# Feature-major x and mem, k/v projected first, and matmuls on zeros before own x lands

## What was changed

x and mem come feature-major from the host, with the gain as one more column, so TensorE no longer turns them. Own x (68 tokens, with a copy by rows for the residual after the conv weights) and far x (124 tokens) are two tiles. VectorE multiplies the gain in; the high and low part of mem are made block by block straight from the loaded tile. Squares are taken on ScalarE, summed over the eight blocks by VectorE and over the partitions by a one-column matmul with -0.5. k/v comes first on TensorE, in two half pieces, then mk in four, then q, then mv; the small tables are loaded later. Ahead of k/v TensorE multiplies six 128x256 tiles of zeros. The scores stand between the two token tiles of the second mv piece.

```diff
-Q_PIECES = 4
+Q_PIECES, MK_PIECES, KV_PIECES = 4, 4, 2
+IDLE_MATMULS = 6
-TILES = ((0, P), (P, TK))
+TILES = ((0, TC), (TC, TK))
...
 (SP, the order of loads)
-            sp.dma_start(x_t[:, :], x_in[0:P, :]).then_inc(x_loaded, 16)
+            sp.dma_start(own_raw.rearrange("p a c -> p (a c)"), x_own_in).then_inc(own_cols_loaded, 16)
+            for k in range(KV_PIECES):
+                load(("kv", "piece", k), w_kv[0][:, k * KD // KV_PIECES * 2 * KV:(k + 1) * KD // KV_PIECES * 2 * KV])
+            sp.dma_start(far_raw.rearrange("p a c -> p (a c)"), x_far_in).then_inc(far_cols_loaded, 16)
+            for half in range(2):
+                load_mem_cols(half)
+                for k in range(MK_PIECES // 2):
+                    load_mk(half * MK_PIECES // 2 + k)
             for k in range(Q_PIECES):
                 load(("q", "piece", k), ...)
-                if k == 0:
-                    sp.dma_start(x_far, x_in[P:TK, :]).then_inc(x_far_loaded, 16)
-            sp.dma_start(mem_t, mem_in).then_inc(mem_loaded, 16)
-            load_all(("kv",), w_kv, 1)
-            load_all(("mk",), w_mk)
             load_all(("mv",), w_mv)
             load_all(("mq",), w_mq)
             for n in range(3):
                 load_all(("conv", n), w_conv[2 * n:2 * n + 2])
+            sp.dma_start(x_t[:, :], x_in).then_inc(x_loaded, 16)
...
 (PE)
+            pe.wait_ge(idle_ready, 1)
+            for _ in range(IDLE_MATMULS):
+                nc.tensor.matmul(bank[7][:, 0:2 * P], idle[:, 0:P], idle, start=True, stop=True)
+            pe.wait_ge(own_gained, 1)
+            ps = bank_for(("kv",))
+            for t, (h_f, (a, b)) in enumerate(zip((own_f, far_f), TILES)):
+                if t == 1:
+                    pe.wait_ge(far_gained, 1)
+                for part in range(KV_PIECES):
+                    w = whole_piece(("kv", "piece", part))
+                    for k in range(count):
+                        last = nc.tensor.matmul(ps[0:b - a, ...], h_f[:, kk, :], w[...], ...)
+            for t, (a, b) in enumerate(TILES):
+                pe.wait_ge(x_summed, t + 1)
+                last = nc.tensor.matmul(sums_bank[0:b - a, t:t + 1], x_sums[:, a:b], minus_half, start=True, stop=True)
+            for part in range(MK_PIECES):
+                pe.wait_ge(mem_split, (part + 1) * KD // MK_PIECES)
+                project_memory("mk", part)
+                if part == 1:
+                    ... # relvec
+            project_whole(("q",), own_f[:, :, 0:T], parts=range(2), of=Q_PIECES)
+            ... # mem_sum: four one-column matmuls
+            project_whole(("q",), own_f[:, :, 0:T], parts=range(2, Q_PIECES), of=Q_PIECES)
+            project_memory("mv", 0)
-            for n in range(2):
-                turn_input(n, x_t[:, n * COLS:(n + 1) * COLS])
-            project_whole(("q",), own_f, parts=range(Q_PIECES // 2), of=Q_PIECES)
-            ... # relvec
-            turn_input(2, x_far)
-            project_whole(("q",), own_f, parts=range(Q_PIECES // 2, Q_PIECES), of=Q_PIECES)
-            for n in range(4):
-                turn_input(3 + n, mem_t[:, n // 2, n % 2 * COLS:(n % 2 + 1) * COLS])
-            ... # k/v, turn q, mk
             pe.wait_ge(k_normed, 1)
             ... # kT
-            project_memory("mv", 0, mv_banks)
+            turn(("q",))
-            ... # scores
-            project_memory("mv", 1, mv_banks)
+            project_memory("mv", 1, between=scores)
...
 (ACT)
+            act_.wait_ge(own_cols_loaded, 16)
+            nc.scalar.activation(own_squares, own_x, ACT.Square).then_inc(x_squared, 1)
+            act_.wait_ge(own_gained, 1)
+            nc.scalar.activation(h_hi[:, :, 0:TC], own_f, ACT.Copy).then_inc(own_hi_ready, 1)
+            act_.wait_ge(far_cols_loaded, 16)
+            nc.scalar.activation(far_squares, far_raw, ACT.Square).then_inc(x_squared, 1)
+            for half in range(2):
+                take_mem_hi(half)      # four activations, scale = gain column
+                if half == 0:
+                    act_.dma_start(rel_sb, rel_in).then_inc(rel_loaded, 16)
+                    act_.dma_start(params[:, :], tables_in).then_inc(tables_loaded, 16)
+                    act_.dma_start(rows[:, :], rows_in).then_inc(rows_loaded, 16)
+                for k in range(MK_PIECES // 2):
+                    split_to("mk", "piece", half * MK_PIECES // 2 + k)
+                if half == 0:
+                    act_.wait_ge(far_gained, 1)
+                    act_.wait_ge(x_summed, 2)
+                nc.scalar.activation(mem_squares[half], mem_cols[:, half * KP:(half + 1) * KP, 0:MEM], ACT.Square)\
+                    .then_inc(mem_squared, 1)
...
 (DVE)
+            def sum_squares(src, dst, made):
+                nc.vector.tensor_reduce(out=dst, in_=src.rearrange("p a c -> p c a"), op=ALU.add, axis=AX.X).then_inc(made, 1)
+            dve.wait_ge(own_cols_loaded, 16)
+            nc.vector.tensor_tensor(own_f, own_x, gain_mix.broadcast_to([P, KD, TC]), ALU.mult).then_inc(own_gained, 1)
+            dve.wait_ge(far_cols_loaded, 16)
+            nc.vector.tensor_tensor(far_f, far_raw, gain_mix.broadcast_to([P, KD, FAR]), ALU.mult).then_inc(far_gained, 1)
+            ... # sums of squares of own and far x
+            for half in range(2):
+                take_mem_lo(half)      # four scalar_tensor_tensor
+                for k in range(MK_PIECES // 2):
+                    split_to("mk", "piece", half * MK_PIECES // 2 + k)
+                ... # after half 0: h_lo, mean of x
+            for half in range(2):
+                dve.wait_ge(mem_squared, half + 1)
+                sum_squares(mem_squares[half], mem_sums[half], mem_summed)
```

More of the change, by code:

```diff
@@ L103, in raw @@
             piece(*key, "piece", k, finishes=[("raw", key)] if k == of - 1 else ())
-    for n in range(2):
[L106 to L120, removed]
+    BANKED.extend([("kv",), ("sums",), ("mk", 0), ("mk", 1)])
+    for k in range(KV_PIECES):
+        piece("kv", "piece", k, finishes=[("kv",)] if k == KV_PIECES - 1 else ())
+    signal(("x_sum",))
+    for k in range(MK_PIECES):
+        piece("mk", "piece", k, finishes=[("mk", 0), ("mk", 1)] if k == MK_PIECES - 1 else ())
+        if k == 1:
+            result("relvec")
+    raw("q", parts=range(2), of=Q_PIECES)
+    signal(("mem_sum",))
+    raw("q", parts=range(2, Q_PIECES), of=Q_PIECES)
+    BANKED.extend([("kT",), ("q",), ("mv", 0), ("mv", 1)])
     piece("mv", "piece", 0)
+    signal(("kT",))
+    signal(("q",))
     for pair in range(GQA // 2):
@@ L291, in trunk @@
         rel_window = attention[0:T, attention_width - QB * TC - 2 * QB * T - NH * TK:][:, 0:FLIP]
-        junk = cut(D, back=attention_width - QB * TC - 2 * QB * T - NH * TK)
+        sums = mv_t.rearrange("p a c -> p (a c)")
+        x_sums, mem_sums = sums[:, 0:TK], [sums[:, (1 + half) * MEM:(2 + half) * MEM] for half in range(2)]
         rel_row = cut(REL, parts=NH, back=attention_width - QB * TC - 2 * QB * T - 2 * NH * TK)
         rel_sb = cut(NH + REL, parts=BUCKETS)
-        gain_slots = [mv_t[:, 0, :], mv_t[:, 1, :], cut(COLS, back=attention_width - QB * TC - 2 * QB * T)]
         cut(0, back=attention_width - QB * TC - 2 * QB * T)
@@ L344, in trunk @@
             GAINED.append(("gain_ffn", m_f[:, at_b, :], m_hi[:, at_b, :], m_lo[:, at_b, :], at_b))
-        X_INPUTS, MEM_INPUTS, FFN_INPUTS = (0, 1, 2), (3, 4, 5, 6), (7, 8)
         w_loaded = [sem(f"w_loaded{s}") for s in range(STAGE_SLOTS)]
         hi_ready, lo_dve = sem("hi_ready"), sem("lo_dve")
-        x_loaded, x_far_loaded, mem_loaded = sem("x_loaded"), sem("x_far_loaded"), sem("mem_loaded")
+        x_loaded = sem("x_loaded")
+        x_squared, x_summed = sem("x_squared"), sem("x_summed")
+        mem_squared, mem_summed = sem("mem_squared"), sem("mem_summed")
+        own_cols_loaded, far_cols_loaded = sem("own_cols_loaded"), sem("far_cols_loaded")
+        mem_cols_loaded = [sem(f"mem_cols_loaded{half}") for half in range(2)]
+        own_gained, far_gained = sem("own_gained"), sem("far_gained")
+        mem_hi_made, mem_split = sem("mem_hi_made"), sem("mem_split")
         tables_loaded, rows_loaded, rel_loaded = sem("tables_loaded"), sem("rows_loaded"), sem("rel_loaded")
@@ L406, in load_all, with load_mem_cols, load_mk @@
                     load((*key, "piece", k), src[k])
-            sp.dma_start(x_t[:, :], x_in[0:P, :]).then_inc(x_loaded, 16)
+            def load_mem_cols(half):
+                sp.dma_start(mem_cols[:, half * KP:(half + 1) * KP, :].rearrange("p a c -> p (a c)"), mem_cols_in[half])\
+                    .then_inc(mem_cols_loaded[half], 16)
+            def load_mk(k):
+                at_k = k * KD // MK_PIECES
+                load(("mk", "piece", k), w_mk[at_k // KP][:, at_k % KP * COLS:(at_k % KP + KD // MK_PIECES) * COLS])
+            sp.dma_start(own_raw.rearrange("p a c -> p (a c)"), x_own_in).then_inc(own_cols_loaded, 16)
+            for k in range(KV_PIECES):
```

(137 more changed lines are left out.)

151 lines of the change are left out of this document (58 added, 93 removed).

## The computation

```python
h = rms_norm(x, norm_mix)              # mean of squares over 1024 features
b_c, c_c, x_c, q, k, v, mq, g = split(einsum("bsd,de->bse", h, w_in))
q = rms_norm(q per head, q_norm); k = rms_norm(k per head, k_norm)
a = sliding_window_attention(q, k, v, rel_bias, sinks)
mh = rms_norm(mem, norm_mem)           # mem: 256 tokens x 1024
mk, mv = split(einsum("bmd,de->bme", mh, w_mem_kv))
...                                    # conv branch, memory attention, gates
x = x + merged @ w_o
x = x + (silu(gt) * val) @ w_down      # after rms_norm, w_up and a causal conv
```

## Where the time went without the edit

| | before |
|---|---|
| time, median of 3 | 253.61 us (253.61 to 255.32) |
| profiled execution, its time | 255.47 us |
| its span, slowest core | 253.2 us |
| spans of the 8 cores | 249.8 to 253.2 us |
| PE busy | 234.2 us (92%) |
| DVE busy | 207.4 us (82%) |
| ACT busy | 180.6 us (71%) |
| moved by DMA | 76.76 MB, mean 303 GB/s |

### Its profile

One profiled execution on the slowest core, in us unless ns is written; L12 is line 12 of the kernel. 1 busy time (PEld: TensorE's weight loads), 2 busy tenths in 40 slices (PEclk: granted clock), 3 DMA queues, 4 the chain that ended last, 5 costly groups with the idle time before them and its releaser, 6 DMA issues.

```text
span 253.2 us, 3010 instructions; the slowest of 8 cores (249.8 to 253.2 us)
## 1 busy us (share of the span) xinstructions
PE 234.2 (92%) x1080; PEld 145.2 (57%) x1080; DVE 207.4 (82%) x219; ACT 180.6 (71%) x254; POOL 52.1 (21%) x44
## 2 busy tenths in 40 slices
PE   1698999999999999799999999799999999997793
PEld 1236687776665566466666664266666666685550
DVE  0316779895899999988859948999999999999934
ACT  4204765949969989678578768569999999998200
POOL 0010310002012000000000000120556667777210
PEclk9999999999999999799999999999999999999999
DMA  7999999999999999769999999999999999999301
GB/s 189 242 373 326 344 303 339 352 325 331 351 342 331 331 349 335 234 220 316 312 321 335 336 342 343 334 386 325 322 334 349 346 331 346 334 311 337 105 0 41
DMA packets 12296, 76.76 MB, mean 303 GB/s; under 512 B 1422, under 2 KB 1784, under 8 KB 3834
## 3 DMA queue, kind: packets, MB, share of 16 engines
q1 hardware_dynamic: 11760, 75.44, 89.7%
q10 hardware_dynamic: 522, 1.14, 1.6%
HBM read 76.04 MB, written 0.27 MB: 301 GB/s over the span
## 4 chain that ended last, share of the span: by engine, by line
PE 45%; DVE 40%; DMA 7%; issue 2%; ACT 1%; SPq 1%; POOL 1%
DVE stage_lo L990 30%; PE bank L469 12%; PE bank L471 12%; PE bank L470 12%; DMA stage<-w_kv_dram 7%; DVE taps L1270 3%; PE bank L553 3%; PE bank L506 2%; PE bank L695 2%; DVE taps L1273 2%; DVE up_t L1276 2%; PE bank L703 1%; POOL stat L927 1%; PE bank L704 1%; SPq L402 1%
## 5 line engine op out<-in xcount | busy, mean ns | idle before, releaser
L990 DVE TENSOR_TENSOR stage_lo<-stage,w_hi 128x2048 fp32r<-128x2048 f32 (+1 forms) x65 | 146.1, 2277 | 9.8 <-ACT w_hi L725 9.6
L725 ACT ACTIVATE w_hi<-stage 128x2048 fp32r<-128x2048 f32 (+1 forms) x65 | 120.2, 1877 | 10.5 <-DMA stage<-w_mq_dram 2.9
L469 PE MATMUL bank<-w_hi,h_hi 128*66 128x512 f32 (+1 forms) x192 | 77.4, 403 | 1.4 <-DVE h_lo L1018 1.4
L471 PE MATMUL bank<-w_hi,h_lo 128*66 128x512 f32 (+1 forms) x192 | 76.3, 397 | 0.0
L470 PE MATMUL bank<-stage_lo,h_hi 128*66 128x512 f32 (+1 forms) x192 | 76.2, 397 | 0.0
L927 POOL TENSOR_TENSOR stat<-stat,neg_half 128x2 f32<-128x2 f32 (+3 forms) x7 | 9.2, 1318 | 146.4 <-DVE stat L1023 146.4
L469 PEld LDWEIGHTS bank<-w_hi,h_hi 128*66 128x66 f32 (+1 forms) x192 | 26.7, 139 | 18.3 <-DVE h_lo L1018 2.3
L471 PEld LDWEIGHTS bank<-w_hi,h_lo 128*66 128x66 f32 (+1 forms) x192 | 26.4, 138 | 18.5 <-issue 0.4
L470 PEld LDWEIGHTS bank<-stage_lo,h_hi 128*66 128x66 f32 (+1 forms) x192 | 26.6, 138 | 15.6 <-issue 0.6
L953 POOL TENSOR_TENSOR act<-up_t 128x128 f32<-128x128 f32 x11 | 19.0, 1723 | 33.1 <-ACT up_t L897 33.1
L743 ACT ACTIVATE tok<-bank,stat 66x512 f32<-66x512 f32 x14 | 9.6, 686 | 15.9 <-PE bank L482 9.0
(11 more groups left out here) (128 smaller groups left out, 219.4 us busy)
## 6 DMA issues: line engine op xcount, KB each, us to landing
stage<-w_up_dram SPq DMA_DIRECT2D x22, 1024.0 KB, 10.2
stage<-w_gate_dram SPq DMA_DIRECT2D x12, 1024.0 KB, 14.4
stage<-w_down_dram SPq DMA_DIRECT2D x8, 1024.0 KB, 12.4
stage<-w_conv_dram SPq DMA_DIRECT2D x6, 1024.0 KB, 29.6
stage<-w_branch_dram SPq DMA_DIRECT2D x6, 1024.0 KB, 7.4
stage<-w_o_dram SPq DMA_DIRECT2D x4, 1024.0 KB, 8.5
stage<-w_q_dram SPq DMA_DIRECT2D x4, 512.0 KB, 10.9
stage<-w_mk_dram SPq DMA_DIRECT2D x2, 1024.0 KB, 22.2
```

The costliest lines, as they stand in the source:

```text
L469: nc.tensor.matmul(dst, x_hi, hi, start=first, stop=False)
L471: return nc.tensor.matmul(dst, x_lo, hi, start=False, stop=last)
L725: nc.scalar.activation(w_hi[:, s % SPLIT_SLOTS, 0:WIDTH[PIECES[n]]], staged(n), ACT.Copy).then_inc(hi_ready, 1)
L990: nc.vector.tensor_tensor(stage_lo[:, n % STAGE_SLOTS, part], staged(n), w_hi[:, s % SPLIT_SLOTS, part].bitcast(f32), ALU.subtract).then_i ...
```

## Measured

New time over old: 1.0641, so slower.

The changed kernel took 271.32 us (median of 5 runs, 270.50 to 271.68) against 253.61 us (253.43 to 255.32) of the kernel before: a ratio of 1.0641, with a 95% interval of 1.0599 to 1.0683. The forecast was 247.5 us. Run again on another chip, beside the kernel before again (the third measurement), the changed kernel took 260.86 us (260.68 to 261.13) against 253.97 us (253.38 to 255.52), a ratio of 1.0262 (1.0225 to 1.0299), with no such core in either.

A forecast was written before the change was run, and what follows sets the result against it. Bound at the start by landed data and TensorE's preparations, then TensorE: shorter work ahead of mk starts mq 7.4 us earlier; less 1.3 us lost leaves 6.1 us, so 253.6 becomes 247.5 us, range 244.0 to 251.3.

The forecast's parts named there:

- k/v from about 6 to 13.5 us, mk from 15.7 us, where mk began at 30.8 us: TensorE's start: k/v comes first, then a short wait for mk's first split at about 15.7 us; mk runs until 27 us.
- The turns and the slow pace of half of q go: Ahead of mk on TensorE: removing the turns saves an estimated 4.6 us, removing half of q's slow pace 2.9 us.
- q until 34.3 us, half of mv until 40 us: TensorE after mk, which ends at 27 us: q ends at 34.3 us and half of mv at 40 us.
- kT, scores and the rest of mv follow, mq near 48 us: TensorE after half of mv: kT, scores and the rest, so mq starts near 48 us, 7.4 us earlier than about 55.4.
- TensorE is busy without a gap to 80 us, so saved time reaches the end: Up to about 80 us TensorE has no gap and VectorE some slack, so time saved ahead of mk reaches the end.
- Something is lost as weights do not land earlier, 1.3 us: Weights of mq and conv land no earlier and the ten slots hold less at first: 1.3 us off the 7.4 us.
- The way to slower: half pieces thin the prefetch: TensorE waits for mq and conv weights, about 3 us for each of three pieces, ending at about 257 us; slower 0.06.

The follow-up runs named there:

- the second run: The changed kernel unaltered, run again on another chip beside the kernel before: 260.86 us against 253.97 us, ratio 1.0262.

## Review

### Why the prediction was wrong

The forecast was 247.5 us, faster, from a sum over TensorE: mk ready 15 us earlier, k/v, mk, q and half of mv one behind the other, so mq 7.4 us earlier, and the rest of the kernel moved with it. The changed kernel took 271.32 us against 253.61 us, and run again on a chip that held no core back, 260.86 us against 253.97 us.

**The main cause of the slowdown that the change makes.** VectorE takes the attention scores later: at 54.0 us on the median core of the second run's trace, where the kernel before has 48.8 us. From that operation on, every core at full clock needs 201.8 to 202.1 us to its end in both kernels, so what is lost ahead of it is lost at the end. The median core's span grew by 6.6 us, from 250.9 to 257.4 us; 5.1 us of that lie ahead of the first score. The other 1.4 us go with a stretch at half clock after a wait of TensorE near 105 us (on such cores the distance is 203.3 to 203.6 us). Before the change, that wait was 1.4 us on seven cores, without a stretch, and 1.9 us with one on the eighth; in the second run's trace it was 2.0 us on all eight, and seven had the stretch. No run takes this stretch away by itself, so its price is read from cores with and without it. On the slowest core of each trace, 253.2 and 259.3 us, both of which have the stretch, all of the 6.1 us lies ahead of the first score.

**Why the scores come later.** In the kernel before, q was projected and taken first, at 21 us, its squares stood at 27 us and k's at 35 us, in time in which VectorE had nothing else; when mv was on TensorE, only the bias and k's gain were left. The change projects q last and leaves the takings of k, mem, mk and q behind the split of mv's first piece. ScalarE begins that split when the weights land, at 32.7 to 35.2 us over the eight cores, and no earlier than in the kernel before, where it began at 31.6 to 33.5 us: the transfers are the bound at the start of both kernels, and core 3 had moved 15.1 MB by 50 us where before it was 15.3 MB (five windows of 10 us, their GB/s added). VectorE therefore stands idle for 4.3 to 6.8 us ahead of that split, and then has everything to do in a row. Taking k, mem, mk and q ahead of the splits, with TensorE's work and all loads as they were, brought the changed kernel from 260.86 to 258.35 us and the scores from 54.0 to 52.0 us. The place of the scores in TensorE's order counts as well: the kernel before with only its scores moved into the middle of mv's second piece took 257.56 us, against 254.5 us of the kernel before on the same chip, scores at 52.0 us instead of 48.8 us. The two shifts, 2.0 and 3.2 us, add up to about the whole, but no run undoes both at once, and with k and q taken early TensorE still waits 1.9 to 2.2 us for VectorE ahead of the scores. How the last 3.2 us divide between place and VectorE's order stays open.

**The reduced clock.** In the 271.32 us it is the larger part. On cores 2, 3, 6 and 7 of the changed kernel the distance from the first score to the end is 211.9 to 213.3 us instead of 201.9 to 203.6 us, and the granted clock is 0.81 from about 77 us to about 236 us: 10 us. Between the profiled executions, 270.5 and 255.47 us, the slowest core's span grew by 14.8 us, of which 4.8 us lie ahead of the first score and 10.0 us behind it. It is not shown to be the change's doing: the kernel before had such cores in six of nine executions on one chip, and the changed kernel had none in four on another. The zeros at the start are not needed for it, since without them it came in four of five executions; nor are TensorE's waits, since without them it came in two of four, and a kernel with one of them kept its clock in four of four. Its cause stays open.

Step by step:

- *k/v from about 6 to 13.5 us, mk from 15.7 us, where mk began at 30.8 us.* Near enough: k/v from 6.6 to 16.0 us, mk from 18.0 us. Far x lands at 11.0 us, later than the sum had it.
- *The turns and the slow pace of half of q go.* Right: TensorE's projections of q take 3.6 us for each half, at full clock (2.4 GHz).
- *q until 34.3 us, half of mv until 40 us.* q until 37.9 us; half of mv until 47.8 us. Here is the first break: a wait of 2.2 us in mv, since its second bank was the one of the sums, which VectorE emptied only after k, and then seven matmuls at half clock.
- *kT, scores and the rest of mv follow, mq near 48 us.* This is the step that failed. The sum had TensorE alone as the bound up to mq. The scores wait for VectorE and ScalarE, whose order I did not lay out in time: mq began at 57.0 us, 9 us later than forecast and later than the 55.4 us of before.
- *TensorE is busy without a gap to 80 us, so saved time reaches the end.* For the kernel before the reading holds: its chain of waits runs along TensorE from the scores at 48.4 us to 75.6 us. It does not follow that time saved on TensorE comes through. The change put VectorE's and ScalarE's small operations behind a landing that did not move, and TensorE then waited for them in several places, once for 1.1 us right ahead of the scores. Taking away two of the new waits (2.3 us in mv, 2.5 us for the norm of mk) moved the time by about 2 us only.
- *Something is lost as weights do not land earlier, 1.3 us.* The fact was right; the size was not, because the late landing also holds back what stands behind it in program order.
- *The way to slower: half pieces thin the prefetch.* That way did not come about. TensorE waits for no weights of mq or conv; the DMA share is 1.0 from 10 to 50 us in both kernels.

### What to carry to other kernels

An engine with no gap in its row may be the bound of a stage and stop being it as soon as its own work gets shorter: lay out what every engine has to do ahead of the stage, and look for the operation from which the distance to the end is the same on all cores. Small takings (squares, means, roots) that stand in program order behind a split wait for its weights even when they don't need them, so put them into the idle time ahead of the landing. Before some per cent are put down to an edit, read the granted clock of every core and run both kernels again.

### What the runs showed of the hardware

The granted clock has a third value beside full and half: 0.81, held for about 160 us, and it comes by pairs of cores: (2, 3) and (6, 7) in the profiled execution, (0, 1) alone in one of the kernel without TensorE's waits. Two rows of windows, from 100 to 120 us, show it on cores 0 and 6 of one execution of the changed kernel (busy time and count by engine, clock, DMA share, GB/s):

```profile
100.00:120.00 20.00, 17.96 (x96) 11.43 (x95) 20.00 (x14) 16.59 (x21) 0.00 (x0) 1.00 0.78 270
```

```profile
100.00:120.00 20.00, 20.00 (x95) 13.05 (x94) 18.21 (x13) 17.17 (x22) 0.00 (x0) 0.81 0.80 283
```

The Trainium skill, page "TensorE: Matmul & The Clock Gate", Part 1, tells of a peak-current limiter that takes a whole die to 13/16 of the clock once a third core on it runs dense matmuls. The value agrees with the 0.81 here. The extent does not: cores 0 and 1 of the same die kept their full clock while 2 and 3 were held. Nor is it certain to come, with eight cores at work: none of the 15 executions on the third chip shows it (seven of the kernel before, four of the changed one, four with k and q taken early). The measurements decide.

The root of k on GpSimd, a 128x4 operation, took 1.01 us on all cores of the kernel before and 2.98 us on seven of eight cores in the second run of the changed one, where VectorE had begun to split a piece 0.17 us earlier; with k taken early and VectorE idle it took 1.01 us again. The Trainium skill, page "GPSIMD Engine Reference", in its table of the engine's interfaces, says that GpSimd shares its SBUF interfaces with VectorE, with contention when VectorE has two SBUF inputs; the split is such an operation, and the trace agrees. It also shows that who begins first matters: in the kernel before the root began about 0.2 us ahead of a split, and both took their usual time, 1.01 and 2.28 us; behind a split it ended 0.87 us after it.
